# A mixer and mixture-of-experts block: router in another order, each expert's scatter one expert later, other banks for the scan's x, products on constants in three places

## The chip, the core and the metric

The kernel runs on one core of a Trainium2 chip. The metric is the device time of one execution in microseconds, as the median of the runs. TensorE (PE) multiplies, VectorE (DVE) and ScalarE (ACT) do the elementwise work, GpSimd (POOL) helps in one stage, and SyncE (SP) issues nearly every transfer. Each engine works through its own list in order, and semaphores tie the lists together.

## What is computed

One layer on 16 meta tokens and 256 tokens of width 1024, in float32: a hybrid of sparse attention and a state-space scan, then 32 experts of which each token takes four.

```python
h = h + hybrid_mixer(rms_norm(h, norm1_g), ...)   # attention branch + SSD scan branch, gated, @ w_out
tok = rms_norm(h, norm2_g)
logits = tok @ w_router + b_router
top_v, top_i = top_k(logits, 4); top_w = softmax(top_v)
dense_w = sum(one_hot(top_i, 32) * top_w, axis=1)
for e in range(32):
    gu = tok @ w_gate_up[e] + b_gate_up[e]        # 1024 x 2048
    gate, up = minimum(gu[:, :1024], 7), clip(gu[:, 1024:], -7, 7)
    act = (up + 1) * (gate * sigmoid(1.702 * gate))
    out += dense_w[:, e:e+1] * (act @ w_down[e] + b_down[e])
return rms_norm(h + out, final_g)[:, 16:]
```

## The kernel before, in words

The program is written by hand, engine by engine, so the order of the code is the order of the queues. `bank(i)` is one of the eight PSUM banks of 128 x 512 float32. A product of 512 columns takes two rows of TensorE in the trace.

**The mixer.** The projections, the convolution and the scan come first (to about 218 us). The scan runs over four groups `g`. TensorE turns x of the group (`turn`, L512) into banks 0 and 1, and waits for `y_read` of the group before, since its output is added up in the same banks. ScalarE copies x out into `xr`, GpSimd scales it (L495 to L505), VectorE makes the decay factors (L1338, L1345), TensorE multiplies (`y_diag`, L572), and VectorE adds up and norms the rows. Attention and the output projections follow (to 537 us); `out_proj` (L833) has four parts, (t, c), for the two row blocks `t` and the two column halves `c`.

**The router.** `turn_rows` turns the new residual rows of a block, VectorE and ScalarE copy them out (`rows_turned`), `router` (L848) makes the 32 logits of a block. Four opening sums (L866, `open_sums`) put the residual into banks 0 to 3, which stay the accumulators of all experts. VectorE takes the top four (L1560 to L1572: `pick` marks them), scales them by the softmax (L1577), sums them to `dense_w` (L1578) and makes `routed` from that (L1579); then it scales the rows to `hn2` (L1581). TensorE counts the places of the tokens (L872 to L874), the tokens of each expert (L877) and turns `dense_w`. VectorE makes the position `posm` and the selection matrix of expert 0 (`select`, L1594).

**The experts.** Each expert takes its tokens in 64 slots. For expert u TensorE does, in this order: `gate_up` (L934, 64 rows in the trace), `turn_selection` (2), `gather` of u+1 (L898, 8), `turn_act` and `turn_tokens` of u+1 (4 + 4), `down` (L958, 32), `start_bias` of u+1 (L914), `scatter` (L968, 8), which adds the expert's rows to banks 0 to 3. ScalarE copies selT, does the sigmoid, copies the gathered rows, copies actT and, behind `down`, y (`y_sb`). VectorE clips gate and up, multiplies (L1614 to L1621) and scales the tokens (L1601). Experts 0 to 26 run in a loop on each engine, the last five are written out. In the last expert `down_bias` (L887) takes the place of `gather` and `turn_tokens`.

**The weights of the experts.** An expert has twelve pieces of 1 MB: eight of gate and up (k = 0 to 7) and four pairs of the down weights. They come in three transfers: gate/up 0 to 3, gate/up 4 to 7, down; each has one place in SBUF and is issued when TensorE has used that place up for the expert before (`gu_free`, `dn_free`). `HELD` names pieces that are loaded into spare SBUF before the loop, so that the later transfers of those experts are shorter. There are seven of them. The last spare place is the residual itself, free after the opening sums.

## Time and profile before

| | us |
|---|---|
| median of 3 runs | 1484.52 (1484.02 to 1488.02) |
| the profiled execution, its own time | 1488.63 |
| its span, first to last instruction | 1486.8 |
| TensorE busy | 1389.7 (93%) |
| VectorE busy | 373.8 (25%) |
| ScalarE busy | 225.0 (15%) |
| GpSimd busy | 48.0 (3%) |
| the chain that ended last: TensorE | 60% of the span |
| the chain that ended last: DMA | 31% |

The busy share is a mean over stages with different limits, and matmuls are pipelined, so a busy TensorE is not TensorE at its peak. The chain of waits follows the work back from the last instruction. In a timeline row stand the start, the length, engine and line, what is written and read, how many instructions are merged, and in brackets the idle time before and what ended it. A row of the windows gives the length, the busy time of PE, PEld (weight loads of TensorE), DVE, ACT and POOL with their instructions, the granted clock of TensorE as a share of 2.4 GHz, the share of the DMA engines in use, and GB/s.

### The profile page before, as it was taken

The numbers are of one execution on the slowest core, as the hardware profiler recorded it, in microseconds if no ns is written. First come the engines' busy times: TensorE is split into PE (matmuls) and PEld (weight loads), VectorE is DVE, ScalarE is ACT, GpSimd is POOL, SyncE is SP. The second block draws the span as 40 slices with busy tenths as digits, with TensorE's granted clock in tenths as the row PEclk, the third lists the DMA queues.
The fourth block names the chain that finished last, engine by engine and source line by source line (L and its number), as shares of the span: only waits on it lengthen the run. The fifth ranks groups of instructions, "written<-read, shape, count | busy, mean of one in ns | idle before, by whom it ended". The sixth has DMA issues, their size and how long they took to land.

```text
span 1486.8 us, 14740 instructions
## 1 busy us (share of the span) xinstructions
PE 1389.7 (93%) x5960; PEld 582.4 (39%) x5960; DVE 373.8 (25%) x881; ACT 225.0 (15%) x456; POOL 48.0 (3%) x37
## 2 busy tenths in 40 slices
PE   7999989998999999999999999999999999999997
PEld 6874444444444443333333333333333333333332
DVE  5657762414310221211111121112111111211211
ACT  2114331023310020100100010001001000100101
POOL 1503110000000000000000000000000000000000
PEclk9999999999999989999999999999999999999998
DMA  9453232072337547999999999999999999999993
...
DMA packets 23232, 473.72 MB, mean 319 GB/s; under 512 B 3776, under 2 KB 3936, under 8 KB 5376
## 3 DMA queue, kind: packets, MB, share of 16 engines
...
q8 instruction: 22, 0.36, 0.1%
q14 instruction: 10, 0.08, 0.0%
q10 hardware_dynamic: 48, 0.03, 0.0%
...
## 4 chain that ended last, share of the span: by engine, by line
PE 60%; DMA 31%; DVE 5%; ACT 2%; issue 1%; POOL 0%; SPq 0%; DVEq 0%; ACTq 0%; POOLq 0%
DMA weights<-in_w_gate_up_dram 31%; PE ps L934 20%; PE ps L640 7%; PE ps L538 6%; PE ps L958 5%; PE ps L720 4%; PE ps L728 4%; PE ps L563 2%; PE ps L512 2%; PE ps L833 2%; PE ps L811 2%; DVE arena L1338 2%; PE ps L968 1%; PE ps L572 1%; ACT hnT L1023 1%
## 5 line engine op out<-in xcount | busy, mean ns | idle before, releaser
L934 PE MATMUL ps<-weights,hnT 128*64 128x512 f32 x2000 | 440.5, 595 | 21.6 <-DMA weights<-in_w_gate_up_dram 21.6
L934 PEld LDWEIGHTS ps<-weights,hnT 128*64 128x64 f32 x2000 | 139.3, 137 | 318.2 <-issue 277.3
L958 PE MATMUL ps<-weights,hnT 128*64 128x512 f32 x1016 | 226.8, 599 | 7.7 <-ACT hnT L1023 7.7
L1023 ACT ACTIVATE hnT<-ps 128x512 f32<-128x512 f32 (+1 forms) x96 | 50.5, 526 | 806.0 <-PE ps L512 574.0
L1614 DVE TENSOR_SCALAR ssmT<-ps 128x512 f32<-128x512 f32 x32 | 22.1, 692 | 525.8 <-PE ps L934 525.8
L958 PEld LDWEIGHTS ps<-weights,hnT 128*64 128x64 f32 x1016 | 70.5, 137 | 143.9 <-issue 128.1
L640 PE MATMUL ps<-weights,hnT 128*128 128x512 f32 x224 | 98.0, 594 | 1.6 <-issue 1.6
L538 PE MATMUL ps<-hnT,weights 128*128 128x272 f32 x352 | 81.4, 393 | 0.0
L538 PEld LDWEIGHTS ps<-hnT,weights 128*128 128x128 f32 x352 | 66.7, 190 | 14.0 <-issue 0.4
L968 PE MATMUL ps<-hnT 64*128 64x512 f32 x256 | 63.6, 615 | 8.8 <-ACT hnT L1023 8.8
L512 PE MATMUL ps<-const,ssmT 128*128 128x128 f32 x320 | 49.2, 284 | 22.1 <-DVE ssmT L1621 21.4
L1023 ACT ACTIVATE arena<-ps 128x512 f32<-128x512 f32 (+6 forms) x89 | 40.6, 489 | 169.4 <-PE ps L640 85.0
L512 PEld LDWEIGHTS ps<-const,ssmT 128*128 128x128 f32 x320 | 33.8, 141 | 77.0 <-DVE ssmT L1621 49.5
L1594 DVE TENSOR_SCALAR ssmT<-const,arena 128x64 f32<-128x64 f32 x64 | 13.3, 251 | 200.6 <-PE ps L914 200.5
L640 PEld LDWEIGHTS ps<-weights,hnT 128*128 128x128 f32 x224 | 41.8, 190 | 53.1 <-issue 53.1
L898 PE MATMUL ps<-arena,ssmT 128*64 128x512 f32 x256 | 62.3, 608 | 0.0
L563 PE MATMUL ps<-weights,hnT 128*128 128x512 f32 x128 | 56.7, 595 | 2.9 <-DVE weights L1352 2.9
L720 PE MATMUL ps<-weights,hnT 128*128 128x512 f32 x128 | 57.6, 607 | 0.0
L728 PE MATMUL ps<-weights,ssmT 128*128 128x512 f32 x128 | 56.4, 596 | 0.0
L968 PEld LDWEIGHTS ps<-hnT 64*128 64x128 f32 x256 | 22.0, 186 | 39.7 <-ACT hnT L1023 24.7
L720 PEld LDWEIGHTS ps<-weights,hnT 128*128 128x128 f32 x128 | 24.7, 195 | 31.3 <-issue 31.3
L563 PEld LDWEIGHTS ps<-weights,hnT 128*128 128x128 f32 x128 | 23.7, 190 | 33.0 <-issue 26.8
...
## 6 DMA issues: line engine op xcount, KB each, us to landing
weights<-in_w_gate_up_dram SPq DMA_DIRECT2D x57, 4096.0 KB, 20.2
weights<-in_w_down_dram SPq DMA_DIRECT2D x30, 4096.0 KB, 20.1
...
```

The source lines that it names most:

```text
L512: return pe.transpose(dst, src, ident[0:src.shape[0], 0:src.shape[0]])
L538: mm = pe.matmul(bank(1 + j % 7)[:, 0:T_ALL], conv_weights(j, k), (xg if j < RAW else hnT)[:, k, :], start=(k == 0), stop=(k == KD - 1))
L563: mm = pe.matmul(bank(7), hnT[:, k, real(t)], wslot(f"Z{g}")[:, k, :], start=(k == 0), stop=(k == KD - 1))
L640: mm = pe.matmul(bank(2 + n % 4), hnT[:, k, real(t)], wslot(name)[:, k, :], start=(k == 0), stop=(k == KD - 1))
L720: mm = pe.matmul(bank(6 + t), hnT[:, k, real(t)], wslot(f"G{b}")[:, k, :], start=(k == 0), stop=(k == KD - 1))
L728: mm = pe.matmul(bank(6 + t), ssmT[:, KD * (b % 2) + k, P * t:P * t + P], wslot(f"OS{b}")[:, k, :], start=(b % 2 == 0 and k == 0), stop=(b ...
L811: mm = pe.matmul(bank(4 + 2 * t + c), attnT[:, k, P * t:P * t + P], wslot(f"OA{c}")[:, k, :], start=(k == 0), stop=(k == KD - 1))
L898: mm = pe.matmul(bank(6)[64 * c:64 * c + 64, :], sel[:, t, :], hn2[:, t, 512 * c:512 * c + 512], start=(t == 0), stop=(t == RT - 1))
L934: mm = pe.matmul(bank(4 + b)[64 * a:64 * a + 64, :], xe[:, 2 * (k % 4) + k // 4, :], w[:, FF * b + 512 * a:FF * b + 512 * a + 512], start= ...
L958: mm = pe.matmul(bank(7)[64 * c:64 * c + 64, :], actT[:, P * j + SLOTS * a:P * j + SLOTS * a + SLOTS], pair[kk % 2][:, 512 * c:512 * c + 5 ...
L968: mm = pe.matmul(bank(2 * t + c), selT[64 * c:64 * c + 64, P * t:P * t + P], y_sb[64 * c:64 * c + 64, :], start=False, stop=False, skip_gr ...
L1023: return nc.scalar.activation(o, i, ACT.Copy)
```

## The change

- **Scan:** x is turned into banks 4 and 5 and waits for ScalarE's copies of the group before, no longer for `y_read`.
- **Router:** the last part of `out_proj` is cut in two, the turns of block 1 and the router products stand between and behind its halves, each half of a router waits for one copy alone. All four opening sums stand ahead of the counts. `routed` comes straight from `pick` and has a semaphore of its own. `hn2` is made by ScalarE. The gather of expert 0 stands ahead of the token counts and the turns of `dense_w`.
- **Experts:** `scatter` of u-1 stands behind `gate_up` of u; the last one follows at the end, with y copied by VectorE. `down_bias` is done in experts 12 and 13, two products each. Expert 0, experts 12 and 13 and experts 25 to 31 are written out on TensorE, with loops between.
- **Products on constants** (`keep_warm`): one before expert 0's bias, and in the last expert two in the place of the gather and a narrow one in the place of the turned tokens.
- **Held pieces:** again seven, on other experts, and expert 31's full transfers come in halves.

```diff
--- before.py
+++ after.py
...
-HELD = {27: [("gu", 0), ("gu", 1)], 28: [("gu", 0)], 29: [("gu", 0)], 30: [("gu", 0), ("dn", 3)], 31: [("gu", 0)]}
+FINE = EXPERTS - 1
+BIASED = 12
+HELD = {25: [("gu", 0)], 26: [("gu", 0)], 27: [("gu", 0)], 28: [("gu", 0)], 29: [("dn", 3)], 30: [("gu", 0)], 31: [("gu", 0)]}
...
+    routed_ok = sem("routed_ok")
+    late_half = {"gu": sem("gu_late_half"), "dn": sem("dn_late_half")}
...
+                sp.dma_start(dst, w_down[bass.ds(e, 1), i, :, cols].rearrange("e p n -> (e p) n")).then_inc(landed or dn_in[i], 16)
+            def load_gate_up(e, i, cols=slice(0, 2 * SLOT), landed=None):
+                sp.dma_start(dst, w_gate_up[bass.ds(e, 1), i, :, cols].rearrange("e p n -> (e p) n")).then_inc(landed or gu_in[i], 16)
-                        sp.wait_ge(freed, (u - ago) * counts + counts // parts * (i + 1))
-                        load(e, i, slice(width * (need[0] - per * i), width * (need[-1] + 1 - per * i)))
+                        halves = [need[:len(need) // 2], need[len(need) // 2:]] if peeled and u == FINE and len(need) == per else [need]
+                        for n, part in enumerate(halves):
+                            sp.wait_ge(freed, (u - ago) * counts + counts * (part[-1] + 1) // KD)
+                            load(e, i, slice(width * (part[0] - per * i), width * (part[-1] + 1 - per * i)), late_half[kind] if n else None)
             for g in range(GROUPS):
-                    pe.wait_ge(y_read, 2 * g)
+                    pe.wait_ge(xrow_ok, 3 * g)
-                        mm = turn(bank(t)[:, P * j:P * j + P], xbcT[:, 4 * g + j, real(t)])
+                        mm = turn(bank(4 + t)[:, P * j:P * j + P], xbcT[:, 4 * g + j, real(t)])
...
-            def out_proj(t, c):
+            def out_proj(t, c, ks=range(KD)):
-                for k in range(KD):
+                for k in ks:
-                mm.then_inc(wo_ps, 1)
-            def turn_rows(t):
-                pe.wait_ge(h2_ok, 2 * t + 2)
-                for k in range(KD):
-                    mm = turn(bank(4 + 2 * t + k // 4)[:, P * (k % 4):P * (k % 4) + P], hrow[:, t, P * k:P * k + P])
+                if ks[-1] == KD - 1:
+                    mm.then_inc(wo_ps, 1)
+            def turn_rows(t, cs):
+                pe.wait_ge(h2_ok, 2 * t + cs[-1] + 1)
+                for c in cs:
+                    for i in range(4):
+                        k = 4 * c + i
+                        mm = turn(bank(4 + 2 * t + c)[:, P * i:P * i + P], hrow[:, t, P * k:P * k + P])
-            def router(t):
-                pe.wait_ge(h2T_dve, t + 1)
-                pe.wait_ge(h2T_act, t + 1)
-                for k in range(KD):
+            def router(t, c):
+                if c == 0:
+                    pe.wait_ge(h2T_dve, t + 1)
+                else:
+                    pe.wait_ge(h2T_act, t + 1)
+                for k in range(4 * c, 4 * c + 4):
                     mm = pe.matmul(bank(4 + 2 * t)[:, 0:EXPERTS], hn2T[:, k, P * t:P * t + P], w_r[:, k, :],
...
-                mm.then_inc(logit_ps, 1)
+                if c:
+                    mm.then_inc(logit_ps, 1)
+            def open_sum(t, c):
+                return pe.matmul(bank(2 * t + c), ident, hrow[:, t, 512 * c:512 * c + 512], start=True, stop=False, skip_group_check=True)
             out_proj(1, 0)
-            turn_rows(0)
-            out_proj(1, 1)
+            turn_rows(0, (0, 1))
+            out_proj(1, 1, range(4))
+            turn_rows(1, (0,))
             pe.wait_ge(wr_ok, 1)
-            router(0)
-            turn_rows(1)
-            router(1)
-            def open_sums(t):
-                for c in range(2):
-                    mm = pe.matmul(bank(2 * t + c), ident, hrow[:, t, 512 * c:512 * c + 512], start=True, stop=False, skip_group_check=True)
-                return mm
-            open_sums(0)
-            pe.wait_ge(dense_ok, 1)
+            router(0, 0)
+            router(0, 1)
+            out_proj(1, 1, range(4, KD))
+            router(1, 0)
+            turn_rows(1, (1,))
+            open_sum(0, 0)
+            router(1, 1)
+            open_sum(0, 1)
+            open_sum(1, 0)
+            open_sum(1, 1).then_inc(scat_ps, 1)
+            pe.wait_ge(routed_ok, 1)
-            for t in range(RT):
-                mm = pe.matmul(bank(4)[:, 0:32], ones, routed[:, t, :], start=(t == 0), stop=(t == 1))
-            for t in range(RT):
-                mm = turn(bank(7)[0:EXPERTS, P * t:P * t + P], dense_w[:, t, :])
-            mm.then_inc(route_ps, 1)
-            open_sums(1).then_inc(scat_ps, 1)
+            def counts():
+                for t in range(RT):
+                    pe.matmul(bank(4)[:, 0:32], ones, routed[:, t, :], start=(t == 0), stop=(t == 1))
+                pe.wait_ge(dense_ok, 1)
+                for t in range(RT):
+                    mm = turn(bank(7)[0:EXPERTS, P * t:P * t + P], dense_w[:, t, :])
+                mm.then_inc(route_ps, 1)
+            def keep_warm(n, width=512):
+                for i in range(n):
+                    pe.matmul(bank(6)[:, 0:width], ident, cst("slots")[:, 0:width], start=True, stop=True)
...
+                if isinstance(u, int) and u == FINE and not whole & set(HELD[u]) and 2 * (i % len(whole)) >= len(whole):
+                    pe.wait_ge(late_half[kind], 16)
+                    return None
...
-            def scatter(u):
-                pe.wait_ge(ysb_ok, u + 1)
+            def scatter(done):
+                pe.wait_ge(ysb_ok, done)
...
-            def unit(u, ahead, peeled=False):
+            def unit(u, ahead, peeled=False, owed=True, biases=()):
                 gate_up(u, peeled)
+                if owed:
+                    scatter(u)
+                down_bias(biases)
                 turn_selection(u)
                 if ahead:
                     gather(u + 1)
-                elif isinstance(u, int):
-                    down_bias(range(3))
+                else:
+                    keep_warm(2)
                 turn_act(u)
                 if ahead:
                     turn_tokens(u + 1)
-                elif isinstance(u, int):
-                    down_bias(range(3, 4))
+                else:
+                    keep_warm(1, P)
                 down(u, peeled)
                 if ahead:
                     start_bias(u + 1)
-                scatter(u)
+            gather(0)
+            counts()
+            turn_tokens(0)
+            pe.wait_ge(xrow_sb, 1)
+            keep_warm(1)
+            start_bias(0)
-            prepare(0)
-            with pe.Fori(0, LOOPED) as u:
+            unit(0, True, owed=False)
+            with pe.Fori(1, BIASED) as u:
+                unit(u, True)
+            unit(BIASED, True, biases=range(2))
+            unit(BIASED + 1, True, biases=range(2, 4))
+            with pe.Fori(BIASED + 2, LOOPED) as u:
+            scatter(EXPERTS)
-                    unit(j + EXPERTS, False, peeled=True)
+                    unit(j + EXPERTS, False, peeled=True, owed=False)
+                    scatter(j + EXPERTS + 1)
...
-                    copy(xr[:, t, :], bank(t)).then_inc(xrow_ok, 1)
+                    copy(xr[:, t, :], bank(4 + t)).then_inc(xrow_ok, 1)
...
-                act_e.wait_ge(hn2T_ps, t + 1)
+                act_e.wait_ge(hn2T_ps, 2 * t + 1)
...
             act_f(stat[:, 11:12], stat[:, 8:9], ACT.Exp)
+            act_e.wait_ge(rstd2, 3)
+            act_f(hn2[:, 0, :], hrow[:, 0, :], ACT.Copy, scale=rstat[:, 6:7]).then_inc(hn2_ok, 1)
             act_e.wait_ge(negv_ok, 1)
...
             i.then_inc(e4_ok, 1)
+            act_f(hn2[:, 1, :], hrow[:, 1, :], ACT.Copy, scale=rstat[:, 7:8]).then_inc(hn2_ok, 1)
             act_f(stat[:, 12:13], stat[:, 8:9], ACT.Sigmoid)
-            act_e.wait_ge(route_ps, 2)
-            copy(dwT[0:EXPERTS].rearrange("p a b -> p (a b)"), bank(7)[0:EXPERTS, 0:256]).then_inc(dwT_ok, 1)
-            def unit(u, ahead):
+            def unit(u, ahead, last=False):
...
-                act_e.wait_ge(dn_free, u * 4 + 4)
-                copy(y_sb, bank(7)).then_inc(ysb_ok, 1)
+                if not last:
+                    act_e.wait_ge(dn_free, u * 4 + 4)
+                    copy(y_sb, bank(7)).then_inc(ysb_ok, 1)
+            act_e.wait_ge(route_ps, 2)
+            copy(dwT[0:EXPERTS].rearrange("p a b -> p (a b)"), bank(7)[0:EXPERTS, 0:256]).then_inc(dwT_ok, 1)
-                unit(u, u < EXPERTS - 1)
+                unit(u, u < EXPERTS - 1, last=u == EXPERTS - 1)
...
             rows_turned(0)
+            rows_turned(1)
             residual(1, 1)
-            rows_turned(1)
-            link(V.reciprocal(rstat[:, 6:8], rstat[:, 6:8]))
+            V.reciprocal(rstat[:, 6:8], rstat[:, 6:8]).then_inc(rstd2, 1)
+            dve.wait_ge(rstd2, 3)
...
+            V.tensor_reduce(routed, pick.rearrange("p t (i e) -> p t e i", i=TOP_K), AX.X, ALU.add).then_inc(routed_ok, 1)
+            dve.wait_ge(routed_ok, 1)
-            link(V.tensor_reduce(dense_w, pick.rearrange("p t (i e) -> p t e i", i=TOP_K), AX.X, ALU.add))
-            V.tensor_scalar(routed, dense_w, 0.0, None, ALU.is_gt).then_inc(dense_ok, 1)
-            for t in range(RT):
-                V.tensor_scalar(hn2[:, t, :], hrow[:, t, :], rstat[:, 6 + t:7 + t], None, ALU.mult).then_inc(hn2_ok, 1)
+            V.tensor_reduce(dense_w, pick.rearrange("p t (i e) -> p t e i", i=TOP_K), AX.X, ALU.add).then_inc(dense_ok, 1)
...
+            tokens_in(0)
-            tokens_in(0)
+            dve.wait_ge(dn_free, EXPERTS * 4)
+            V.tensor_copy(y_sb, bank(7)).then_inc(ysb_ok, 1)
```

**TensorE, from the opening sums to expert 0.** Before (L866 opening sums, L872 to L874 places, L877 counts, L898 gather):

```order
L848 MATMUL ps<-arena 128x32 [waits h2T_act,h2T_dve]
L848 MATMUL ps<-arena 128x32 x7
L866 MATMUL ps<-hrow,const 128x512 x2
L872 MATMUL ps<-arena,const 128x32 [waits dense_ok]
L873 MATMUL ps<-arena,ones 128x32
L874 MATMUL ps<-arena,const 128x32
L877 MATMUL ps<-arena,ones 128x32 x2
L512 MATMUL ps<-const,arena 32x128 x2
L866 MATMUL ps<-hrow,const 128x512 x2
L898 MATMUL ps<-arena,ssmT 64x512 [waits hn2_ok,dwT_ok,sel_ok,count_ok,bias_free]
L898 MATMUL ps<-arena,ssmT 64x512 x3
```

With the change (L865 opening sums, L887 to L889 places, L920 gather, L894 counts, L518 turns):

```order
L859 MATMUL ps<-arena 128x32 [waits h2T_act]
L859 MATMUL ps<-arena 128x32 x3
L865 MATMUL ps<-hrow,const 128x512 x3
L887 MATMUL ps<-arena,const 128x32 [waits routed_ok]
L888 MATMUL ps<-arena,ones 128x32
L889 MATMUL ps<-arena,const 128x32
L920 MATMUL ps<-arena,ssmT 64x512 [waits sel_ok,hn2_ok]
L920 MATMUL ps<-arena,ssmT 64x512 x3
L894 MATMUL ps<-arena,ones 128x32 x2
L518 MATMUL ps<-const,arena 32x128 [waits dense_ok]
L518 MATMUL ps<-const,arena 32x128
L518 MATMUL ps<-const,ssmT 128x128 [waits xrow_sb]
```

The gather of expert 0 moved ahead of the counts and the two turns of `dense_w`, and no opening sum stands behind the places any more.

**ScalarE, from the root of the norm to expert 0's rows.** Before:

```order
L1020 ACTIVATE arena<-arena,stat 128x2 [waits rstd2]
L1020 ACT_TABLE_LOAD
L1020 ACTIVATE stat<-stat 128x1
L1020 ACTIVATE arena<-arena 128x4 [waits negv_ok]
L1020 ACTIVATE arena<-arena 128x4
L1020 ACT_TABLE_LOAD
L1020 ACTIVATE stat<-stat 128x1
L1023 ACTIVATE arena<-ps 32x256 [waits route_ps]
L1023 ACTIVATE ssmT<-ps 128x512 [waits xrow_ps2]
```

With the change:

```order
L1059 ACTIVATE arena<-arena,stat 128x2 [waits rstd2]
L1059 ACT_TABLE_LOAD
L1059 ACTIVATE stat<-stat 128x1
L1059 ACTIVATE arena<-hrow,arena 128x1024 [waits rstd2]
L1059 ACTIVATE arena<-arena 128x4 [waits negv_ok]
L1059 ACTIVATE arena<-arena 128x4
L1059 ACTIVATE arena<-hrow,arena 128x1024
L1059 ACT_TABLE_LOAD
L1059 ACTIVATE stat<-stat 128x1
L1062 ACTIVATE ssmT<-ps 128x512 [waits xrow_ps2]
L1062 ACTIVATE arena<-ps 32x256 [waits route_ps]
```

Two scalings of the residual (128 x 1024, to `hn2`) stand ahead of and behind the exponentials, and the copy of the turned `dense_w` moved behind the copy of the gathered rows.

**TensorE in the loop, from the end of gate and up.** Before (L898 gather, L958 down):

```order
L934 MATMUL ps<-weights,hnT 64x512 x3
L939 REGISTER_ALU
L512 MATMUL ps<-const,ssmT 128x128 [waits selw_ok]
L512 MATMUL ps<-const,ssmT 128x128
L895 REGISTER_ALU [waits hn2_ok]
L898 MATMUL ps<-arena,ssmT 64x512 [waits sel_ok]
L898 MATMUL ps<-arena,ssmT 64x512 x3
L512 MATMUL ps<-const,ssmT 128x128 [waits act_ok]
L512 MATMUL ps<-const,ssmT 128x128 x3
L512 MATMUL ps<-const,ssmT 128x128 [waits xrow_sb]
L512 MATMUL ps<-const,ssmT 128x128 x3
L958 MATMUL ps<-weights,hnT 64x512 [waits dn_in0,selT_ok,actT_ok]
```

With the change (L993 scatter, L920 gather):

```order
L959 MATMUL ps<-weights,hnT 64x512 x3
L993 MATMUL ps<-hnT 128x512 [waits ysb_ok]
L993 MATMUL ps<-hnT 128x512 x3
L964 REGISTER_ALU
L518 MATMUL ps<-const,ssmT 128x128 [waits selw_ok]
L518 MATMUL ps<-const,ssmT 128x128
L917 REGISTER_ALU [waits hn2_ok]
L920 MATMUL ps<-arena,ssmT 64x512 [waits sel_ok]
L920 MATMUL ps<-arena,ssmT 64x512 x3
L518 MATMUL ps<-const,ssmT 128x128 [waits act_ok]
L518 MATMUL ps<-const,ssmT 128x128 x3
L518 MATMUL ps<-const,ssmT 128x128 [waits xrow_sb]
```

The scatter (of the expert before) now stands between gate and up and the turns of the selection.

## Rows read from the trace of the kernel before

**Rows 1.** The view of windows, 711 to 1316 us; columns per the text above.

```profile
711.00:1316.00 605.00, 558.94 (x2616) 188.81 (x2614) 93.50 (x210) 58.55 (x105) 0.00 (x0) 1.00 1.00 432
```

**Rows 2.** The chain that ended last, 1236 to 1324 us: start, length, what.

```profile
1236.33 21.81 DMA weights<-in_w_gate_up_dram
1258.18 7.11 PE ps L934 x32
...
1316.53 7.11 PE ps L934 x32
```

**Rows 3.** Timeline, the DMA queue of SyncE: expert 1's gate and up.

```profile
564.98 0.35 SPq L371 DMA_DIRECT2D weights<-in_w_gate_up_dram  x1
```

**Rows 4.** Timeline, TensorE, one expert of the loop.

```profile
669.37 13.95 PE L934 MATMUL ps<-weights,hnT 128*64 128x512 f32 x64
683.25 0.44 PE L512 MATMUL ps<-const,ssmT 128*128 128x128 f32 x2
683.62 1.94 PE L898 MATMUL ps<-arena,ssmT 128*64 128x512 f32 x8
686.24 1.09 PE L512 MATMUL ps<-const,ssmT 128*128 128x128 f32 x8 [0.68 <-DVE ssmT L1621]
687.58 7.09 PE L958 MATMUL ps<-weights,hnT 128*64 128x512 f32 x32 [0.25 <-ACT hnT L1023]
...
695.36 1.99 PE L968 MATMUL ps<-hnT 64*128 64x512 f32 x8 [0.26 <-ACT hnT L1023]
697.28 3.22 PE L934 MATMUL ps<-weights,hnT 128*64 128x512 f32 x14
```

**Rows 5.** Timeline, ScalarE and VectorE in that expert.

```profile
683.73 0.38 ACT L1023 ACTIVATE hnT<-ps 128x256 f32<-128x256 f32 x1 [16.33 <-PE ps L512]
684.10 0.63 ACT L1020 ACTIVATE ssmT<-ssmT 128x512 f32<-128x512 f32 x1
...
685.49 0.69 DVE L1621 TENSOR_TENSOR ssmT<-ssmT 128x512 f32<-128x512 f32 x1
```

**Rows 6.** Timeline, TensorE in the scan, group 1.

```profile
136.48 1.75 PE L512 MATMUL ps<-const,arena 128*128 128x128 f32 x14 [1.51 <-DVE arena L1358]
...
147.83 2.00 PE L572 MATMUL ps<-arena 128*128 128x64 f32 x16 [0.36 <-DVE arena L1345]
```

**Rows 7.** Timeline, TensorE and VectorE, from router to expert 0.

```profile
540.92 1.97 PE L848 MATMUL ps<-arena 128*128 128x32 f32 x16 [0.78 <-DVE arena L1543]
542.73 3.22 PE L866 MATMUL ps<-hrow,const 128*128 128x512 f32 x4
...
544.51 0.42 DVE L1572 TENSOR_TENSOR arena<-const,arena 128x256 f32<-128x256 f32 x1
...
545.83 0.58 DVE L1578 TENSOR_REDUCE arena<-arena 128x64 f32<-128x256 f32 x1
...
548.72 0.42 DVE L1594 TENSOR_SCALAR ssmT<-const,arena 128x64 f32<-128x64 f32 x2
...
552.81 2.28 PE L898 MATMUL ps<-arena,ssmT 128*64 128x512 f32 x8
...
557.76 4.46 PE L934 MATMUL ps<-weights,hnT 128*64 128x512 f32 x20
```

**Rows 8.** Windows of one microsecond, behind the router and in the last expert.

```profile
543.00:544.00 1.00, 1.00 (x2) 0.28 (x2) 0.92 (x7) 0.02 (x1) 0.00 (x0) 0.65 0.80 344
1469.00:1470.00 1.00, 1.00 (x5) 0.26 (x3) 0.00 (x0) 0.00 (x0) 0.00 (x0) 0.50 0.00 0
```

**Rows 9.** Timeline, TensorE and ScalarE, the last expert.

```profile
1463.48 0.44 PE L512 MATMUL ps<-const,ssmT 128*128 128x128 f32 x2
...
1468.25 8.78 PE L958 MATMUL ps<-weights,hnT 128*64 128x512 f32 x32
...
1479.43 1.00 ACT L1020 ACTIVATE ssmT<-ps 128x1024 f32<-128x1024 f32 x1
```

**Rows 10.** The page's DMA issues: KB each, median us to landing.

```profile
weights<-in_w_down_dram SPq DMA_DIRECT2D x30, 4096.0 KB, 20.1
```

5 lines of the change are left out of this document (1 added, 4 removed).

## The prediction

> **What bounds the kernel now.** I read the waits by stage, since the busy share (TensorE 93%) says little. The windows view comes first: from 711 to 1316 us the 16 DMA engines are full and move 432 GB/s while TensorE has idle time [rows 1]. The chain of waits then shows who ends last there: the transfer of an expert's gate and up weights, 21.81 us, then the 32 products on its second half, 7.11 us, and again [rows 2]. Two experts take 1316.53 - 1258.18 = 58.35 us, so 29.17 us for one. An expert is twelve pieces of 1 MB (gate/up k = 0 to 7, and four pairs of the down weights), so a piece costs 29.17 / 12 = 2.431 us. The stream starts with the first refill, 564.98, which is 7.22 us after expert 0 begins at 557.76 [rows 3, 7]. Whatever starts expert 0 earlier moves the whole stream.
>
> At the front, TensorE sets the pace: 697.28 - 669.37 = 27.91 us an expert [rows 4]. It does so again at the end, where pieces held in spare buffers make transfers shorter. Expert 26 still waits for its transfer (products from 1316.53); the turn of the selection of expert 31 starts at 1463.48 [rows 2, 9]. Between the end of expert 26's gate and up, 1323.55, and that are 139.93 us = 5 x 27.99. So the end has three terms: when expert 0 starts, how the last experts are paced, and the tail.
>
> **The scan: nothing.** The turns of x wait 1.51 us for VectorE in groups 1 to 3 [rows 6]. In other banks they start that much earlier. But the next step of the chain, the products at 147.83, waits for VectorE itself, 0.36 us [rows 6]; VectorE's work there, like ScalarE's copy of x (behind its squares of y), starts from the group before and is not moved. I take 0. Nothing there starts later, so no loss; the other bound is the whole wait, 3 x 1.51 = 4.5 us.
>
> **The router.** Until the logits TensorE's work is the same: it loses an idle 0.78 us in front of the last router products and gains one opening sum, 0.86 us at full clock. The logits stay at 542.9 [rows 7]. Behind them:
> 1. VectorE sums the picks right after L1572, which ends at 544.93, in 0.58 us: `routed` at 545.5. Now it is made from the sum that ends at 546.41, behind the softmax weights [rows 7].
> 2. The weights then take what they take now, 546.41 - 544.93 = 1.48 us, to 547.05. TensorE's three counting products fit beside this. Position (two small operations) and selection (0.42) take 0.9 us and end at 548.0; now at 549.14 [rows 7].
> 3. The gather of expert 0 starts at 552.81 now, since counts, two turns and two opening sums stand ahead of it [rows 7]. It then starts at 548.05: 4.8 us gained. hn2 is made by ScalarE at about 1 us a half, done by 546.4; if later than 548.0 the gather waits for it.
> 4. Gather 1.9, ScalarE's copy 0.6 (counts and turns of the weights run beside it), turns 0.66, g2 multiply 0.69 beside one added product (0.86), bias 0.4: gates start at 552.65, against 557.76. That is 5.1 us at full clock.
>
> The clock was granted at 0.65 in 543 to 544 and then at 0.50, the 1.2 GHz level, after router products and turns; the two opening sums there took 3.22 us [rows 7, 8]. Work ahead of 543 is alike in the change, so I let the three remaining opening sums run at half clock: they end near 547.2, counts near 548.2, selection at 549.2, a loss of 1.2 us. **Taken: 3.9 us.** If the half clock lasts to the gather and through the added product, 0.5 us is left; the ends are 0.5 and 5.1.
>
> **The expert loop.** Scatter of expert u-1 now stands behind gate and up of expert u. Before, from the end of gate and up: turns 0.37, gather 1.72, a wait of 0.90 (0.68 idle), turns and a copy 1.34, down 6.92, bias and the wait for the y copy 0.86, scatter 1.92, with 13.88 of gate and up: 27.91 [rows 4]. Afterwards: scatter 1.92 and turns 0.37 (2.29); the wait added is on ScalarE, whose copy of selT (0.38) now stands behind them, and the sigmoid (0.63) behind that, so VectorE's product (0.69) ends at 4.2, not at 2.93 [rows 5]. Gather ends at 4.01, so TensorE waits 0.2. Turns and the ACT copy to 5.6, down to 12.52, bias to 12.95: a period of 13.88 + 12.95 = **26.85 us**. Bounds: 26.6 with no wait at all, 27.91 if it all comes back.
>
> Where DMA binds (29.17) this is worth nothing; nor is it at the front, where the queue is already full. The buffers are freed soon enough: a transfer is asked for 21.8 us ahead of its landing and needs 9.7. The moved `down_bias` (two products of four in each of experts 12 and 13, about 1.8 us each) is covered by 29.17 - 26.85 = 2.3; uncovered it costs 3.4.
>
> **The held pieces** are still seven, now on experts 25 to 31. Let L24 be the landing of the last part of expert 24: now 1258.14 [rows 2], afterwards 3.9 us earlier. Then 11 pieces for each of experts 25 to 28 (26.74 us), 12 up to 29's, whose held piece is of its down weights: L29 = L24 + 4 x 26.74 + 29.17 = L24 + 136.13. TensorE alone would be ready at L24 + 26.9 + 4 x 26.85 = 134.3, so it waits there 1.8 us. Experts 30 and 31 need 10 and 11 pieces and go by TensorE. Turns of expert 31: L24 + 136.13 + 2 x 26.85 + 6.94 = L24 + 196.8 = 1454.9 with L24 unmoved, against 1463.48. **Taken: 8.5 us** (6.5 at a period of 27.4 in which TensorE binds all along; 9 at 26.6). The split of expert 31's transfers costs and gives nothing, as they land 2 us ahead of need.
>
> **The tail.** Now: down starts 4.77 us after the turns of 1463.48, takes 8.78 us (7.09 in an ordinary expert; the clock was granted at 0.50), and ScalarE's squares start at 1479.43, behind its copy of y and a table load [rows 4, 8, 9]. Together 15.95 us. Afterwards: scatter of 30 goes ahead, the two products on constants (1.72 us) end inside the wait for `act`; down at 5.6; at full clock 7.1; y copied by VectorE 0.75 and half a scatter 1.0, the table load over by then: 14.5. **Taken: 1.45 us.** If the clock falls again, it is 0.2 lost; at best 2.
>
> **Sum.** 0 + 3.9 + 8.5 + 1.5 = 13.9 us. The profiled execution took 1488.63 us (span 1486.8) and becomes 1474.7. It stands 4.1 us above the median of 1484.52; the terms are waits inside the span, so I take them from the median: **1470.6 us**.
>
> **Rivals.**
> A. The scan's wait counts in full, 4.5 us more: 1466.1. For it: it stands in all three groups. Against: the next products wait for VectorE, not for these turns.
> B. The late scatter gives nothing (period 27.91, the ScalarE copies coming last). Then expert 31 is at L24 + 7.0 + 7 x 27.91 = L24 + 202.4, 5.6 us later: 1476.2. For: two copies now stand in a row on ScalarE. Against: their durations are known.
> C. The router doesn't start the stream earlier, because of the half clock or hn2 late: 1474.5.
> D. B and C together: 1480.1, within noise (0.3%, 4.5 us, is what a measurement can tell from no change).
> E. Slower: instruction fetch. TensorE now goes through straight code, a loop, two straight experts, a loop and seven straight experts; before, one loop and five. One entry into code not yet loaded, at expert 25, might wait like a weight transfer in the full queue, 20.1 us from issue to landing [rows 10]. It decides from 18.4 us on (13.9 + 4.5): 1470.6 + 20.1 = 1490.7. Against: the exit at expert 27 is inside the 139.93 us above, which hold 0.4 us in all over 5 x 27.91. The Trainium skill (Runtime: NRT & Kernel Launch, "Instruction fetch mechanics") says that a taken branch out of the loaded window must fetch its target before execution goes on; by it alone the added loops cost something, of a size that only the queue would set.
>
> **Chances.** Forecast 0.68, A 0.07, B 0.10, C 0.08, D 0.04, E 0.03. The range takes in A, B and C with their bounds: 1465.0 to 1476.5. Faster by over 0.3%: forecast, A, B, C: 0.93. Same: D, 0.04. Slower: E, 0.03.
>
> **What would show it.** The products of 147.83 stay where they are (A: up to 1.5 us earlier for each group). The gather of expert 0 starts near 549 and gates near 554 (C: 557). PE-paced experts repeat every 26.85 us (B: 27.9); in the middle 29.17 stays. Expert 29 waits 1 to 2 us for its transfer, none behind it. The last down takes 7.1 us and the squares follow the scatter, not a table load. A gap on TensorE of many us at expert 1, 12, 14 or 25 would be E. The forecast is wrong most easily if the stream's rate differs from one piece in 2.431 us, since 365 pieces hang on it.

## The result, and the profile after

| | kernel before | changed kernel |
|---|---|---|
| median of the runs, us | 1488.0 (1484.03 to 1491.79; 20 runs) | 1482.86 (1480.91 to 1486.08; 20 runs) |
| profiled execution, us | 1488.63 | 1482.59 |
| its span, us, and TensorE's mean granted clock | 1486.8, 0.993 | 1480.8, 0.981 |

The ratio is 0.9965, with a 95% interval of 0.9955 to 0.9974: 5.1 us faster, by more than the 0.3% that a measurement tells from no change, and less than half of the 13.9 us forecast. In the larger set of runs the kernel before stands at 1488.0, 3.5 us above the median of three on which the prediction was put, and close to its profiled execution. So the profile is the better base, and differences are read between the two profiled executions: 6.0 us.

First the page of the changed kernel: its span, and the busy time of each engine.

```profile
span 1480.8 us, 14685 instructions
PE 1407.2 (95%) x5968; PEld 594.1 (40%) x5968; DVE 374.6 (25%) x880; ACT 222.9 (15%) x457; POOL 48.0 (3%) x37
```

TensorE is busier than before in a shorter span, at a lower clock. Where that is shows in the scan. TensorE's timeline there, group 1 (start us, us, engine, line, and in brackets the idle time before a row and what ended it):

```profile
134.73 1.69 PE L518 MATMUL ps<-const,arena 128*128 128x128 f32 x14
...
136.71 7.03 PE L569 MATMUL ps<-weights,hnT 128*128 128x512 f32 x16
...
145.70 1.09 PE L620 MATMUL ps<-weights,arena 16*128 16x512 f32 x2 [1.08 <-POOL weights L511]
147.75 3.66 PE L578 MATMUL ps<-arena 128*128 128x64 f32 x16 [0.96 <-DVE arena L1387]
151.20 2.02 PE L625 MATMUL ps<-weights,arena 128*128 128x512 f32 x2
...
223.20 2.38 PE L646 MATMUL ps<-weights,hnT 128*128 128x512 f32 x5 [1.55 <-issue]
```

The turns of x no longer wait (1.51 us before), and the products that stood at 147.83 stand at 147.75 [rows 6]. But they take 3.66 us instead of 2.00. The last row is the first projection behind the scan. In the kernel before it stands 5.17 us earlier:

```profile
218.03 4.53 PE L640 MATMUL ps<-weights,hnT 128*128 128x512 f32 x10 [1.55 <-issue]
```

The windows view of the changed kernel, stretches of 4 us (columns: length, busy us and count of PE, PEld, DVE, ACT and POOL, then the granted clock, the DMA share and GB/s):

```profile
144.00:148.00 4.00, 1.96 (x9) 0.92 (x8) 3.96 (x8) 2.03 (x4) 1.55 (x2) 0.97 0.00 0
148.00:152.00 4.00, 4.00 (x17) 3.65 (x18) 1.37 (x5) 0.00 (x0) 0.00 (x0) 0.50 0.01 4
...
208.00:212.00 4.00, 4.00 (x5) 1.53 (x6) 3.51 (x11) 1.26 (x2) 0.00 (x0) 0.50 0.00 2
```

And the same view of the kernel before:

```profile
144.00:148.00 4.00, 3.64 (x16) 1.78 (x14) 3.97 (x8) 1.51 (x3) 1.63 (x2) 1.00 0.00 0
148.00:152.00 4.00, 3.60 (x20) 2.29 (x20) 3.04 (x11) 1.59 (x4) 0.00 (x0) 1.00 0.02 4
...
208.00:212.00 4.00, 4.00 (x11) 1.75 (x10) 3.88 (x6) 0.00 (x0) 0.00 (x0) 1.00 0.00 0
```

Before, TensorE was busy for 3.64 us of the four ahead of 148 and was granted its full clock, 2.4 GHz, afterwards. Now it is busy for 1.96, and then granted 0.50, the 1.2 GHz level. The same happens, for a shorter time, in groups 2 and 3: there the sixteen products take 2.51 and 2.97 us.

The wait in the attention is in both kernels, and the clock falls behind it in both. In the changed kernel, TensorE:

```profile
345.79 0.97 PE L766 MATMUL ps<-arena 64*128 64x144 f32 x8 [0.79 <-ACT arena L1062]
349.79 1.76 PE L766 MATMUL ps<-arena 64*128 64x144 f32 x8 [3.02 <-DVE arena L1535]
351.48 9.37 PE L726 MATMUL ps<-weights,hnT 128*128 128x512 f32 x16
```

The router and the start of expert 0, TensorE, which answer to [rows 7]:

```profile
552.78 0.39 PE L889 MATMUL ps<-arena,const 128*128 128x32 f32 x2
554.78 1.94 PE L920 MATMUL ps<-arena,ssmT 128*64 128x512 f32 x8 [1.61 <-DVE ssmT L1635]
...
559.04 0.62 PE L936 MATMUL ps<-bias_parts,arena 96*64 96x512 bf16 x4
559.47 2.77 PE L959 MATMUL ps<-weights,hnT 128*64 128x512 f32 x12
```

The gather (L920) takes 1.94 us, not 2.28: the clock stays at full here. The stream in the middle is what it was, 431 GB/s instead of 432 [rows 1], though TensorE's clock is 0.98 and the products after the wait for a transfer take 8.78 us in nearly every second expert, where they took 7.11. First the windows view of the changed kernel, one window:

```profile
700.00:1260.00 560.00, 530.91 (x2422) 179.76 (x2418) 84.59 (x190) 50.79 (x95) 0.00 (x0) 0.98 1.00 431
```

Then its timeline, TensorE, one of these experts:

```profile
648.21 8.78 PE L959 MATMUL ps<-weights,hnT 128*64 128x512 f32 x32 [2.25 <-DMA weights<-in_w_gate_up_dram]
```

The chain of waits of the changed kernel, at expert 24 and over the last experts (start us, us, what):

```profile
1238.91 21.82 DMA weights<-in_w_gate_up_dram
...
1260.78 7.09 PE ps L959 x32
...
1375.38 23.01 DMA weights<-in_w_gate_up_dram
...
1398.43 7.09 PE ps L959 x32
...
1418.48 13.73 PE ps L959 x64
...
1445.17 13.74 PE ps L959 x64
1458.91 1.92 PE ps L993 x8
```

Expert 30 to expert 31 is 1445.17 - 1418.48 = 26.69 us. The tail, TensorE's timeline:

```profile
1464.32 7.09 PE L983 MATMUL ps<-weights,hnT 128*64 128x512 f32 x32 [0.46 <-ACT hnT L1062]
1472.20 1.99 PE L993 MATMUL ps<-hnT 64*128 64x512 f32 x8 [0.80 <-DVE hnT L1682]
```

**Where the 6.0 us come from.** Five marks cut both spans: the first projection behind the scan (218.03 before, 223.20 after), the first turns of rows (529.62, 536.16), expert 0's first product (557.76, 559.47), the second half of expert 24 (1258.18, 1260.78), and the end of expert 31's gate and up (1463.48, 1458.91). The last figure is the chain's; TensorE's timeline has it at 1458.84, so the last two rows of the table hold to 0.1 us.

| stretch | before, us | after, us | difference | forecast |
|---|---|---|---|---|
| to the end of the scan | 218.03 | 223.20 | +5.17 | 0 |
| projections, attention | 311.59 | 312.96 | +1.37 | not priced |
| router, start of expert 0 | 28.14 | 23.31 | -4.83 | -3.9 |
| expert 0 to expert 24 | 700.42 | 701.31 | +0.89 | 0 |
| expert 24 to 31 | 205.30 | 198.13 | -7.17 | -8.5 |
| tail | 23.32 | 21.89 | -1.43 | -1.45 |
| sum | | | -6.0 | -13.9 |

### The profile page after: what moved, and what is told of

It reads as the page before. It is cut to its first block, busy times and chain, and to the rows that moved or that the text cites. A ratio compares the mean times of both kernels' runs of the same rounds, so it can differ in the third digit from the quotient of the medians.

```text
span 1480.8 us, 14685 instructions
## 1 busy us (share of the span) xinstructions
PE 1407.2 (95%) x5968; PEld 594.1 (40%) x5968; DVE 374.6 (25%) x880; ACT 222.9 (15%) x457; POOL 48.0 (3%) x37
## 3 DMA queue, kind: packets, MB, share of 16 engines
HBM read 472.18 MB, written 1.08 MB: 320 GB/s over the span
## 4 chain that ended last, share of the span: by engine, by line
PE 58%; DMA 36%; DVE 3%; ACT 1%; issue 1%; POOL 0%; SPq 0%; DVEq 0%; ACTq 0%; POOLq 0%
DMA weights<-in_w_gate_up_dram 36%; PE ps L959 20%; PE ps L646 7%; PE ps L544 6%; PE ps L726 4%; PE ps L734 4%; PE ps L983 3%; PE ps L569 2%; PE ps L839 2%; PE ps L817 2%; PE ps L518 2%; DVE arena L1380 1%; PE ps L578 1%; PE ps L993 1%; PE ps L920 1%
## 5 line engine op out<-in xcount | busy, mean ns | idle before, releaser
L959 PE MATMUL ps<-weights,hnT 128*64 128x512 f32 x2000 | 455.5, 610 | 34.5 <-DMA weights<-in_w_gate_up_dram 34.5
L959 PEld LDWEIGHTS ps<-weights,hnT 128*64 128x64 f32 x2000 | 145.8, 140 | 328.5 <-issue 265.4
L983 PE MATMUL ps<-weights,hnT 128*64 128x512 f32 x1016 | 225.1, 595 | 0.7 <-ACT hnT L1062 0.7
L983 PEld LDWEIGHTS ps<-weights,hnT 128*64 128x64 f32 x1016 | 70.1, 137 | 132.9 <-issue 126.8
L993 PE MATMUL ps<-hnT 64*128 64x512 f32 x256 | 63.6, 615 | 0.8 <-DVE hnT L1682 0.8
L920 PE MATMUL ps<-arena,ssmT 128*64 128x512 f32 x256 | 62.0, 605 | 1.6 <-DVE ssmT L1635 1.6
L518 PE MATMUL ps<-const,ssmT 128*128 128x128 f32 x320 | 55.7, 289 | 4.1 <-DVE ssmT L1662 0.7
L518 PEld LDWEIGHTS ps<-const,ssmT 128*128 128x128 f32 x320 | 33.2, 140 | 61.8 <-DVE ssmT L1662 26.8
L993 PEld LDWEIGHTS ps<-hnT 64*128 64x128 f32 x256 | 22.0, 186 | 41.9 <-issue 40.2
```

Source lines behind the costliest of these rows:

```text
L518: return pe.transpose(dst, src, ident[0:src.shape[0], 0:src.shape[0]])
L920: mm = pe.matmul(bank(6)[64 * c:64 * c + 64, :], sel[:, t, :], hn2[:, t, 512 * c:512 * c + 512], start=(t == 0), stop=(t == RT - 1))
L959: mm = pe.matmul(bank(4 + b)[64 * a:64 * a + 64, :], xe[:, 2 * (k % 4) + k // 4, :], w[:, FF * b + 512 * a:FF * b + 512 * a + 512], start= ...
L983: mm = pe.matmul(bank(7)[64 * c:64 * c + 64, :], actT[:, P * j + SLOTS * a:P * j + SLOTS * a + SLOTS], pair[kk % 2][:, 512 * c:512 * c + 5 ...
L993: mm = pe.matmul(bank(2 * t + c), selT[64 * c:64 * c + 64, P * t:P * t + P], y_sb[64 * c:64 * c + 64, :], start=False, stop=False, skip_gr ...
```

## The experiments

My theory: the scan's new order of waits costs 5 us through TensorE's clock; the other parts bring what they bring whatever the scan does. Rivals: the other banks cost it, or nothing in the scan does and the experts simply bring less. In each set the kernel before was run on the same chip; its median is given beside each.

**e1: the change with the old scan** (kernel before 1487.41 in this set and in e2 to e4).

```diff
-                    pe.wait_ge(xrow_ok, 3 * g)
+                    pe.wait_ge(y_read, 2 * g)
...
-                        mm = turn(bank(4 + t)[:, P * j:P * j + P], xbcT[:, 4 * g + j, real(t)])
+                        mm = turn(bank(t)[:, P * j:P * j + P], xbcT[:, 4 * g + j, real(t)])
```

(and ScalarE's copy reads `bank(t)` again.)

> The changed kernel with the scan of before (x turned into banks 0 and 1, behind y_read). Clock theory: in the changed scan the waits of TensorE lie together behind the turns of y, the clock falls to 1.2 GHz in groups 1 to 3, and the scan takes 75.5 us from the decay products of group 1 to the first projection instead of 70.2. With the old scan the clock stays at 2.4 GHz there, these 5.2 us come back, and the kernel is about 10 us faster than the kernel before (the changed one is 5.1 faster). Rival, the clock fell by chance of that run or from something ahead of the scan: nothing comes back, 5 us faster than before as the changed kernel is.

Measured: 1476.99 us, ratio 0.9933 (0.9911 to 0.9956). The first projection stands at 217.95, expert 0's first product at 553.54. Without the scan's part the change brings 10.4 us of the medians (6.5 to 13.2 by the interval).

**e2: the kernel before with the new scan alone.** The same lines, the other way round.

> The kernel before with the scan of the change alone. Clock theory: about 5 us slower than the kernel before, with the granted clock at 0.5 for some us in each of groups 1 to 3. My prediction's step (no cost, at best 4.5 us gained): within 1 us of the kernel before, or faster.

Measured: 1494.3 us, ratio 1.0043 (1.0026 to 1.0061): the scan's part alone makes the kernel slower, by 6.9 us of the medians. Its waits are those of the changed kernel (1.10 and 0.96 us), and its products at 147.36 take 3.67 us. From group 0's small state product, which the change doesn't touch, to the first projection it is 103.54 us, where the kernel before takes 98.31 and the changed kernel 103.57.

**e3: the other banks, but the old wait.** The changed kernel, with one line taken back.

```diff
-                    pe.wait_ge(xrow_ok, 3 * g)
+                    pe.wait_ge(y_read, 2 * g)
```

> The changed kernel with x turned into banks 4 and 5 but behind the old wait on y_read, so that only the banks differ from the old scan. Clock theory: the waits are spread as before, the clock stays up, 10 us faster than the kernel before, like the kernel with the old scan. Rival, the banks themselves cost (ScalarE or TensorE slower on them): stays near 5 us faster than before, with the scan at 75 us.

Measured: 1477.47 us, ratio 0.994 (0.9918 to 0.9961). From group 0's state product to the first projection it is 98.34 us, as in e1. So the banks are free of cost, and the wait decides. TensorE's timeline of e3, group 1:

```profile
135.99 1.75 PE L518 MATMUL ps<-const,arena 128*128 128x128 f32 x14 [1.50 <-DVE arena L1400]
...
147.34 2.00 PE L578 MATMUL ps<-arena 128*128 128x64 f32 x16 [0.37 <-DVE arena L1387]
```

The idle time ahead of the products at 147.34 is 1.87 us here, in two places 11 us apart with 7 us of projection products between. In the changed kernel it is 1.08 + 0.96 = 2.04 us, in places 1 us apart. Nothing was gained by moving it, since GpSimd and VectorE hand on their results when they did before.

**e4: the new scan, its waits filled.** The changed kernel, with a product on constants in each of the two waits of groups 1 to 3, into bank 5, which nobody uses then.

```diff
                     y_turn(g - 1)
+                    pe.matmul(bank(5), ident, cst("slots")[:, 0:512], start=True, stop=True)
...
                          xmdec[0:N_META, :], start=True, stop=True).then_inc(state_ps, 1)
+                if g:
+                    pe.matmul(bank(5), ident, cst("slots")[:, 0:512], start=True, stop=True)
```

> The changed kernel with two products on constants (128x512, 0.86 us each at full clock) in groups 1 to 3: one in the wait behind the turns of y, one in the wait behind the small state product. The order is otherwise that of the change. Clock theory: the clock stays at 2.4 GHz, group period 27.05 us, 10 us faster than the kernel before. If the order itself (which product waits for what) were what costs, the added products could not help: 5 us faster or less.

Measured: 1477.28 us, ratio 0.994 (0.9916 to 0.9963). TensorE's timeline of e4, group 1:

```profile
118.73 1.09 PE L621 MATMUL ps<-weights,arena 16*128 16x512 f32 x2 [0.98 <-POOL weights L511]
...
143.54 1.02 PE L616 MATMUL ps<-const 128*128 128x512 f32 x2
144.80 1.09 PE L621 MATMUL ps<-weights,arena 16*128 16x512 f32 x2 [0.23 <-POOL weights L511]
145.82 1.13 PE L623 MATMUL ps<-const 128*128 128x512 f32 x2
146.85 2.00 PE L578 MATMUL ps<-arena 128*128 128x64 f32 x16
```

Same order, waits for the same engines, more work on TensorE, and the 5 us are back. This is what tells the clock apart from the order as such. No window of 4 us from 144 to 212 has a clock under 0.97. The first projection stands at 217.06, 0.9 us ahead of e1, but these 0.9 us are there before the order differs. Group 0's state product is at 118.73 in e4, and in e1 at:

```profile
119.61 1.09 PE L620 MATMUL ps<-weights,arena 16*128 16x512 f32 x2 [0.98 <-POOL weights L511]
```

From there to the first projection it is 98.33 us in e4 and 98.34 in e1. At a steady clock the new order is worth nothing.

**e5: the experts' part alone** (kernel before 1488.34 in this set and in e6 to e8). The kernel before, with the late scatter, the new table of held pieces, the two halves, the biases, the products on constants in the last expert and VectorE's last copy; `prepare(0)` is kept.

```diff
             prepare(0)
-            with pe.Fori(0, LOOPED) as u:
+            unit(0, True, owed=False)
+            with pe.Fori(1, BIASED) as u:
...
+                if owed:
+                    scatter(u)
+                down_bias(biases)
```

> The kernel before with the experts' part of the change alone: scatter one expert late, the held pieces and the halved loads of the last expert, the down bias products inside experts 12 and 13, the products on constants in the last expert, VectorE's last copy; router and scan as before. By the accounting of the two traces (L24 to the last expert's selection 205.30 -> 198.13, the tail 23.32 -> 21.89, the stream up to expert 24 0.69 longer) this is worth 7.2 + 1.4 - 0.7 = 7.9 us: about 1479.5 where the kernel before takes 1487.4. Rival 1, the parts work only together (the router's part is what lets the first experts' transfers come in time): under 5 us gained. Rival 2, as the prediction priced it (8.5 + 1.45): 9.95 gained, about 1477.5.

Measured: 1480.81 us, ratio 0.9941 (0.992 to 0.9963), 7.5 us of the medians. Theory and second rival both lie in the interval (5.5 to 11.9 us); the first rival, that the parts need each other, is out.

**e6: the router's part alone.** The kernel before, with the other half of the diff.

```diff
-            prepare(0)
+            gather(0)
+            counts()
+            turn_tokens(0)
+            pe.wait_ge(xrow_sb, 1)
+            keep_warm(1)
...
+            start_bias(0)
             with pe.Fori(0, LOOPED) as u:
```

> The kernel before with the router's part of the change alone: routed marks by a reduce of their own, rows normalised on ScalarE, turns of rows and router products interleaved with the output projection, gather and turns of expert 0 ahead of the counts' end. Theory: the gate of the stream comes earlier by what the two traces give, 28.14 - 23.35 = 4.8 us, and all of it reaches the end because experts 1 to 24 are paced by the transfers: about 1482.6 against 1487.4, granted clock in the router 1.0 where the kernel before has 0.5 after 543. The prediction's own term is 3.9, with 5.1 at full clock. Rival: part of it is lost because the first expert's weights aren't there yet, or the last experts wait for the stream: 0 to 2 us gained.

Measured: 1486.17 us, ratio 0.9986 (0.9969 to 1.0002), 2.2 us of the medians; the interval doesn't quite reach the 4.8 expected, nor exclude zero. In its profile the router does take 553.31 - 530.02 = 23.29 us instead of 28.14, so expert 0 starts as early as expected and expert 24 too. The rest goes in the last expert. TensorE's timeline of e6:

```profile
1462.55 2.07 PE L904 MATMUL ps<-arena 32*128 32x512 f32 x2
1464.55 9.08 PE L975 MATMUL ps<-weights,hnT 128*64 128x512 f32 x32
```

These two took 1.12 and 8.78 us in the kernel before: the clock falls earlier in the last expert here. From expert 31's gate and up to the end of the span it is 38.8 us, against 37.2. This accounts for 1.6 us of this one execution; why the median gives as little stays open. The fastest of its 12 runs, 1484.07, is no faster than the fastest of the kernel before in this set, 1483.63. And the router of before doesn't always take 28.14 us: in e2, which has the same code there, it takes 562.22 - 535.70 = 26.52, with the first opening sums still at full clock (1.96 us, not 3.22).

**e7: the old table of held pieces.** e1, with `HELD` as before and no halves in the last expert.

```diff
-FINE = EXPERTS - 1
+FINE = -1
-HELD = {25: [("gu", 0)], 26: [("gu", 0)], 27: [("gu", 0)], 28: [("gu", 0)], 29: [("dn", 3)], 30: [("gu", 0)], 31: [("gu", 0)]}
+HELD = {27: [("gu", 0), ("gu", 1)], 28: [("gu", 0)], 29: [("gu", 0)], 30: [("gu", 0), ("dn", 3)], 31: [("gu", 0)]}
```

> The changed kernel with the old scan, and with the old table of held pieces and no halves in the last expert, so that only the shorter expert period (26.7 instead of 27.9 us on TensorE) acts on the last seven experts. Beside the same kernel with the new table (1476.99 in the first set). Theory: both the table and the period are needed; with the old table experts 25 and 26 stay at the transfers' 29.2 us and five experts gain 1.2 us each, so that 6 of the 7.2 us stay and the table alone is worth 1 to 3 us: 1478 to 1480. Rival: the table carries the term, 1483 to 1485. Rival: the table is worth nothing, 1477.

Measured: 1477.13 us, ratio 0.9922 (0.9896 to 0.9948), against e1's 0.9933. The medians show nothing of the new table, but the intervals are too wide to tell 1 to 3 us from none. By the profiles it is 1.0 us: from expert 24's first product to expert 31's it is 192.6 us here, 191.6 in e1 and 199.5 in the kernel before. The shorter period alone carries 6.9 of these 7.9 us. Windows view of e7, which has the old scan, two windows:

```profile
148.00:152.00 4.00, 4.00 (x19) 2.97 (x20) 2.78 (x11) 1.39 (x3) 0.00 (x0) 0.70 0.02 4
204.00:208.00 4.00, 4.00 (x12) 2.23 (x11) 2.22 (x10) 1.16 (x2) 0.00 (x0) 0.57 0.01 2
```

With the old order the clock falls in the scan too, now and then (in e7 and e8, not in e1 and e3). With the new order unfilled it falls in both profiles, the changed kernel's and e2's, and the mean clocks of their other runs are alike.

**e8: no products on constants.** e1 without `keep_warm`.

```diff
-                else:
-                    keep_warm(2)
...
-                else:
-                    keep_warm(1, P)
...
-            pe.wait_ge(xrow_sb, 1)
-            keep_warm(1)
```

> The changed kernel with the old scan and without the products on constants (one ahead of expert 0's first product, two and one in the last expert's waits). Theory: the one ahead of expert 0 counts nothing; without those in the last expert TensorE's clock is at half in the last down products, as in the kernel before (8.78 us there, 7.09 with them), and these lie on the chain that ends last: 1.5 to 2 us slower than with them, about 1478.7 against 1476.99. Rival: the clock holds without them, since the biases no longer stand there, and nothing changes: 1477.

Measured: 1475.55 us, ratio 0.9909 (0.9883 to 0.9936). The rival is right: nothing gets slower, and the 1.4 us below e1 are within the intervals. TensorE's timeline of e8, the last expert, in which a wait of 1.79 us is now left empty:

```profile
1459.69 0.66 PE L518 MATMUL ps<-const,ssmT 128*128 128x128 f32 x4 [1.79 <-DVE ssmT L1656]
...
1461.04 7.09 PE L983 MATMUL ps<-weights,hnT 128*64 128x512 f32 x32 [0.69 <-ACT hnT L1056]
```

So the full clock in the last expert doesn't come from the products on constants. The scatter of 64-row products and the missing bias products come with the new order; which of them keeps the clock was not told apart.

**e9: half a gate block in the attention's wait** (kernel before 1487.87 in this set, e9 to e11). e4, with four of the eight products of the second gate block ahead of the second pair's scores. Their 3.6 us are real work, moved.

```diff
-            def gate(n):
+            def gate(n, ks=range(KD)):
...
-                    gate(n)
+                    gate(n, range(4 * n, KD))
...
             for p in range(PAIRS):
+                if p == 0:
+                    gate(1, range(4))
                 if p + 1 < PAIRS:
                     scores(p + 1)
```

> The changed kernel with the scan's waits filled by products on constants (e4), and with four of the eight products of the second gate block moved ahead of the second pair's scores, into the wait of 3.02 us that ends with DVE's maximum of the first pair. No work is added. Theory: the wait goes and with it the half clock in the 10 us behind it; from the first pair's scores to the first turn of probabilities 13.57 us become about 9.0, and 4.5 us reach the end: about 1472.8 against e4's 1477.3. Rival 1: the wait comes back as one for the probabilities, 1 to 2 us gained. Rival 2: the wait goes but the clock falls anyway, 3 us gained.

Measured: 1473.91 us, ratio 0.9911 (0.9897 to 0.9926), 3.4 us below e4 by the medians of two sets, whose intervals overlap. TensorE's timeline of e9:

```profile
341.98 0.97 PE L770 MATMUL ps<-arena 64*128 64x144 f32 x8 [0.79 <-ACT arena L1068]
342.88 3.70 PE L729 MATMUL ps<-weights,hnT 128*128 128x512 f32 x8
346.52 0.97 PE L770 MATMUL ps<-arena 64*128 64x144 f32 x8
347.42 3.70 PE L729 MATMUL ps<-weights,hnT 128*128 128x512 f32 x8
350.96 1.25 PE L518 MATMUL ps<-const,weights 128*32 128x128 f32 x10
...
545.05 3.58 PE L926 MATMUL ps<-arena,ssmT 128*64 128x512 f32 x8 [1.61 <-DVE ssmT L1641]
```

From the first pair's scores to the first turns of probabilities it is 350.96 - 341.98 = 8.98 us, 13.57 in e4, and from the scan's end to the turns of rows 307.05, 311.6 in e4: the 4.6 us are there. In this execution the router gave back 1.6 of them. Its wait of 1.61 us is that of the changed kernel, yet the gather behind it takes 3.58 us, at half clock.

**e10: another table of held pieces.** e4, with the held piece of expert 29 and that of expert 31 exchanged, and halves only for expert 31's second gate and up part.

```diff
-HELD = {25: [("gu", 0)], 26: [("gu", 0)], 27: [("gu", 0)], 28: [("gu", 0)], 29: [("dn", 3)], 30: [("gu", 0)], 31: [("gu", 0)]}
+HELD = {25: [("gu", 0)], 26: [("gu", 0)], 27: [("gu", 0)], 28: [("gu", 0)], 29: [("gu", 0)], 30: [("gu", 0)], 31: [("dn", 3)]}
...
-                        halves = [need[:len(need) // 2], need[len(need) // 2:]] if peeled and u == FINE and len(need) == per else [need]
+                        halves = [need[:len(need) // 2], need[len(need) // 2:]] if peeled and u == FINE and (kind, i) == ("gu", 1) else [need]
...
```

> The changed kernel with the scan's waits filled (e4), and another table of held pieces: expert 29 holds its first gate and up piece instead of its last down piece, expert 31 its last down piece instead of its first gate and up piece, and only the second gate and up part of expert 31 is loaded in two halves. The bytes are the same. Theory: the 3.27 us that expert 29 waits in the changed kernel come from its whole first part being due at once; with a piece of it held they go, and unless expert 31's down weights come late all of it reaches the end: about 1474.2 against 1477.3. Rival: the stream as a whole sets the last expert and the wait moves to expert 30 or 31: 1477.

Measured: 1473.71 us, ratio 0.9913 (0.9898 to 0.9927), 3.6 us below e4, again with intervals that overlap. From expert 24's second half to the end of expert 31's gate and up the profiles have 195.8 us, 198.1 in e4: 2.3 us of it. Of the wait for a transfer in expert 29 (3.31 us in e4) this much is left in e10, and experts 30 and 31 have none. Its timeline, TensorE:

```profile
1388.66 7.09 PE L962 MATMUL ps<-weights,hnT 128*64 128x512 f32 x32 [1.28 <-DMA weights<-in_w_gate_up_dram]
```

**e11: all three.** e9 and e10 together.

> e9 and e10 together: the changed kernel with the scan's waits filled, half a gate block in the attention's wait, and the other table of held pieces. Theory: the gains add, since the one lies ahead of the stream's gate and the other behind it: 4.5 + 3.1 = 7.6 us below e4's 1477.3, about 1469.7. Rival: one of them takes nothing, 1473 to 1474.

Measured: 1470.06 us (1468.44 to 1472.28), ratio 0.989 (0.9871 to 0.9909), 17.8 us of the medians below the kernel before in its set, where the changed kernel's ratio is 0.9965: faster than both. The gains of e9 and e10 add, as expected. Its profiled execution has no half clock anywhere ahead of the stream; the gather of expert 0 and its first product, TensorE:

```profile
542.91 1.94 PE L926 MATMUL ps<-arena,ssmT 128*64 128x512 f32 x8 [1.61 <-DVE ssmT L1641]
...
547.61 1.91 PE L965 MATMUL ps<-weights,hnT 128*64 128x512 f32 x8
```

**e12: the router's wait filled too** (kernel before 1488.9). e11 with three products on constants.

```diff
+            for i in range(3):
+                pe.matmul(bank(4), ident, cst("slots")[:, 0:512], start=True, stop=True)
             gather(0)
             counts()
```

> e11 with three more products on constants (128x512, into bank 4), ahead of the gather of expert 0, in the 1.61 us in which TensorE waits for the selection of expert 0. The profile of e11 has no half clock ahead of the stream, that of e9 has it from 545 on behind this same wait, and expert 0's first product is 3.8 us later there. Theory: in part of the runs of e11 (1471.2 and 1472.3 of its four, beside 1468.4 and 1468.9) the clock falls there; with the wait filled it falls in none, the product of expert 0 stands at 547 to 548 in the profile and the median comes to e11's lower pair: 1468.7, with a narrower spread. Rival: e11's spread has another cause, and the median stays at 1470.0 with the same spread.

Measured: 1469.66 us (1469.32 to 1472.71), ratio 0.9878 (0.9856 to 0.99). Not told apart from e11. The three products take 2.82 us, more than the 1.61 us that were empty, so the gather comes about 1 us late; three of the four runs lie within 0.4 us, and the fourth, the profiled one, lost its clock in another place. TensorE's timeline of e12:

```profile
119.69 1.09 PE L621 MATMUL ps<-weights,arena 16*128 16x512 f32 x2 [0.98 <-POOL weights L511]
120.75 3.52 PE L578 MATMUL ps<-arena 128*128 128x64 f32 x16
```

In the changed kernel the wait of 0.97 us at 119.63 left the sixteen products behind it at 2.00 us. That a filled wait makes the router safe stays unshown.

## Why the prediction missed

**The step that failed** is the scan's: "I take 0. Nothing there starts later, so no loss". The first half held: the products of 147.83 are at 147.75, and at a steady clock the new order is worth nothing (98.33 us in e4, 98.34 in e1), as the 0 said and far from the 4.5 of the other bound. The conclusion did not. Starts were compared, and not the time that the work takes. The turns went ahead, but the chain is paced by VectorE, so TensorE's idle time did not go: it came back 10 us later, beside the other wait. TensorE was then busy for half of the four microseconds ahead of 148, and the work behind ran at half clock. That cost 5.26 us in the profile (103.57 against 98.31 from group 0's state product) and 5.2 in e2, and it went when the wait was put back (e1, e3) or filled (e4). No rival covered it; the one on the slower side was about instruction fetch. The router's part of the prediction priced a fall of the clock from the same view, so the rows for it were at hand.

**The projections and the attention** had no term. The wait of 3.02 us is the same in both kernels and the clock falls in both; how long it lasts differed by 1.37 us between these two executions. The changed kernel and e2, the two with the new scan and nothing in its waits, have the longest such stretches, 312.96 and 312.93 us; those of before, e1, e3 to e8 and e10 have 311.59 to 312.51. So up to 1.3 us here may come from the scan as well, which would go with the 6.9 us of e2's median; no run tests it. e9 shows what the whole place is worth: 4.6 us.

**The router** brought 4.83 us; 3.9 was taken, 5.1 was the end at full clock. The prediction let half clock cost 1.2 us there, and in the changed kernel it doesn't fall. e9 shows that it can, at 1.6 us. With the gather 18.6 us behind the first turns of rows, the working of that step (548.05, which is 18.4 behind) was right to 0.2 us. About 1.6 of the 4.83 us are luck of the base: the profile of before had its half clock in the router, and e2's, with the same code, takes 26.52 us there and not 28.14.

**Expert 0 to 24** was taken as unmoved and lost 0.89 us. Half clock in nearly every second expert is hidden by the transfers, as 431 GB/s in place of 432 shows. The 0.89 us come with the experts' part: all eleven profiles that have it hold 701.3 to 701.7 us here, whether expert 24 runs at full clock or not, and the three without it (before, e2, e6) 700.3 to 700.4. They are lost in the first experts: from the second half of expert 6 on (735.70, before 733.20) both kernels keep 29.17 us an expert. Which step of the new order costs them stays open.

**The last experts** brought 7.17 us for 8.5. The mechanism was right, the size off. The period is 26.69 us, better than 26.85 (whose terms add up to 26.83). The term that was mis-sized is the landing of expert 29's weights: it stood 1398.43 - 1260.78 = 137.65 us behind expert 24's mark, not 136.13, which is 2.458 us for each of the 56 pieces in place of 2.431. So expert 29 waited 3.27 us, not 1.8, though TensorE was ready 134.4 us behind that mark, as worked out (134.3). The table itself did little: 1.0 us by the profiles of e7 and e1, nothing by their medians, while exchanging two pieces (e10) brings 2.3 us in the profiles and 3.6 in the medians.

**The tail** came out at 1.43 us for 1.45, with the last down at 7.09 us. The products on constants have no part in that (e8).

**Instruction fetch**, rival E: no gap of many microseconds stands at any of the new loops' ends; the stretch from expert 0 to 24 holds 0.89 us more in all. The Trainium skill's rule (Runtime: NRT & Kernel Launch, "Instruction fetch mechanics") says that a taken branch out of the loaded window fetches its target first; what this costs here, if anything, lies within that; no run separates it from the rest of the experts' part.

**The base.** The 13.9 us were taken from a median of three runs, 1484.52; twenty give 1488.0. From there the same sum would be 1474.1, still 8.8 us too low, so the base made the miss larger and didn't cause it.
